# Two-layer kernel: the bias rows computed and stored before the latents, and feed-forwards started by channel blocks

## What was changed

The three bias matmuls stand ahead of the attention latents' products, in other PSUM banks (6, 7, 1), and ScalarE evicts them and issues their store right after it has scaled its share of `hT`, behind six small broadcast loads on the same queue. The feed-forward's start goes by channel blocks of 128: TensorE turns four token tiles of one channel block into one bank, VectorE scales the block (all of it; ScalarE had half), ScalarE makes the high half and VectorE the low half, and TensorE runs that block for three weight blocks at once. Post rows of tiles 4 to 7 stand between the first half's blocks on VectorE and ScalarE. In the second half a block's low half stands ahead of the next block's scaling.

```diff
--- before.py
+++ after.py
@@ -561,6 +561,14 @@
     mod_sum(pe, K, MODS[7], 0)
     B.until(0, V, "modulation 0")
 
+    pe.wait_ge(*D["hot"].at("hot"))
+    for i, o in enumerate(range(0, 1152, 512)):
+        n, b = min(512, 1152 - o), BIAS_BANK[i]
+        pe.wait_ge(*B.free(b))
+        mm = pe.matmul(bank(K, b)[0:8, 0:n], K.relb[0:33, :], K.oh[0:33, o:o + n], start=True, stop=True, skip_group_check=True)
+        B.until(b, S, ("bias", i))
+    mm.then_inc(*T.up("bias"))
+
     wa, la = ring_tile(K, "att a", 8, 256)
     wb, lb = ring_tile(K, "att b", 8, 200)
     pe.wait_ge(*la.at("att a"))
@@ -582,13 +590,6 @@
     for m in (1, 2):
         for n in range(16):
             lora_tensor(pe, K, m, n)
-    pe.wait_ge(*D["hot"].at("hot"))
-    for i, o in enumerate(range(0, 1152, 512)):
-        n = min(512, 1152 - o)
-        pe.wait_ge(*B.free(2 * i))
-        mm = pe.matmul(bank(K, 2 * i)[0:8, 0:n], K.relb[0:33, :], K.oh[0:33, o:o + n], start=True, stop=True, skip_group_check=True)
-        B.until(2 * i, S, ("bias", i))
-    mm.then_inc(*T.up("bias"))
     for i in range(len(ROW_STEPS) + 1):
         if i < len(ROW_STEPS):
             row_tensor(pe, K, ROW_STEPS[i], ROW_BANK[i])
@@ -596,6 +597,9 @@
             mod_sum(pe, K, ROW_STEPS[i - 1], ROW_BANK[i - 1])
         if round_beside(i) is not None:
             front_tensor(pe, K, 0, round_beside(i))
+
+
+BIAS_BANK = 6, 7, 1
 
 
 def round_beside(i):
@@ -1027,11 +1031,18 @@
     for k in SCALED_BY_ACT:
         s.activation(K.hT[:, k, :], K.hT[:, k, :], ACT.Identity, scale=K.AB[:, 0, k:k + 1],
                      bias=K.AB[:, 1, k:k + 1]).then_inc(*S.up(("hT", k)))
+
+    s.wait_ge(*T.at("bias"))
+    for i, o in enumerate(range(0, 1152, 512)):
+        n = min(512, 1152 - o)
+        s.activation(K.oh[0:8, o:o + n], bank(K, BIAS_BANK[i])[0:8, 0:n], ACT.Copy).then_inc(*S.up(("bias", i)))
     for g, (j, nm) in enumerate(((2, "mix_post_norm"), (5, "ffn_post_norm"))):
         s.dma_start((K.GB, K.GB2)[g], bcast(I["ada_b"][0:1, j * 1024:(j + 1) * 1024], 1024)).then_inc(*D["gb"].up(by=16))
         s.dma_start(K.nrow[:, g, :], bcast(I[nm][0:1, :], 1024)).then_inc(*D["gb"].up("gb", 16))
     s.dma_start(K.kvB, bcast(I["kv_norm"][0:1, :], 128)).then_inc(*D["m2"].up(by=16))
     s.dma_start(K.ikB, bcast(I["idx_k_norm"][0:1, :], 64)).then_inc(*D["m2"].up("m2", 16))
+    s.wait_ge(*S.own())
+    s.dma_start(K.vbd.ap(), K.oh[0:8, :].unsqueeze(1).to_broadcast([8, 128, 1152])).then_inc(*D["bias"].up("bias", 16))
     for t in range(NT):
         s.wait_ge(*T.at(("att", 1, t)))
         s.activation(K.att[:, t, 256:456], bank(K, 2 + (2 * t + 1) % 6)[:, 0:200], ACT.Copy).then_inc(*S.up(("att", 1, t)))
@@ -1049,13 +1060,6 @@
         low_scalar(s, K, m)
         for _ in range(steps):
             next(K.sums, None)
-
-    s.wait_ge(*T.at("bias"))
-    for i, o in enumerate(range(0, 1152, 512)):
-        n = min(512, 1152 - o)
-        s.activation(K.oh[0:8, o:o + n], bank(K, 2 * i)[0:8, 0:n], ACT.Copy).then_inc(*S.up(("bias", i)))
-    s.wait_ge(*S.own())
-    s.dma_start(K.vbd.ap(), K.oh[0:8, :].unsqueeze(1).to_broadcast([8, 128, 1152])).then_inc(*D["bias"].up("bias", 16))
     for i in range(len(ROW_STEPS) + 1):
         j = round_beside(i)
         if i < len(ROW_STEPS):
@@ -2471,38 +2475,102 @@
         return self.f0[p_, f_, s_] if f_ < 16 else self.f1[p_, f_ - 16, s_]
 
 
+
+
+
+TURN_BANKS = (1, 3, 5, 6, 7), (6, 7)
+
+
+def turn_block(pe, K, P, h, k, b):
+    for t in range(4 * h, 4 * h + 4):
+        if k == 0:
+            pe.wait_ge(*K.S.at(("normed", P.name, t)))
+        if t == 4 * h:
+            pe.wait_ge(*K.bank.free(b))
+        tr = pe.transpose(bank(K, b)[:, t % 4 * 128:t % 4 * 128 + 128], P.y[:, t, k * 128:(k + 1) * 128], K.ident)
+    tr.then_inc(*K.T.up(("turned block", P.name, h, k)))
+    K.turn_bank[P.name, h, k] = b
+    K.bank.until(b, K.V, ("scaled block", P.name, h, k))
+
+
 def ffn_start_tensor(pe, K, name, P):
-
-    for t in range(4):
-        post_turn(pe, K, P, t, (2 * t, 2 * t + 1))
-    channel_block(pe, K, name, 0, 0, (0,))
-    channel_block(pe, K, name, 1, 2, (0,))
-    post_turn(pe, K, P, 4, (6, 7))
-    channel_block(pe, K, name, 2, 4, (0,))
-    post_turn(pe, K, P, 5, (1, 3))
-    post_turn(pe, K, P, 6, (6, 7))
-    post_turn(pe, K, P, 7, (1, 3))
     for n in range(3):
-        channel_block(pe, K, name, n, 2 * n, (1,))
+        pe.wait_ge(*K.V.at(("cut", name, n)))
+    for h in range(2):
+        ahead = len(TURN_BANKS[h])
+        for k in range(ahead):
+            turn_block(pe, K, P, h, k, TURN_BANKS[h][k])
+        for n in range(3):
+            pe.wait_ge(*K.bank.free(2 * n + h))
+        for k in range(8):
+            pe.wait_ge(*K.V.at(("split", name, h, k)))
+            for n in range(3):
+                wh, wl = weight_pair(K, name, n)
+                mm = product3(pe, [bank(K, 2 * n + h)], (wh[:, k, :], wl[:, k, :]), [(K.hi[:, k, tokens(h)], K.lo[:, k, tokens(h)])],
+                              k == 0, k == 7)
+                if h and k == 7:
+                    mm.then_inc(*K.T.up(("used", name, n)))
+            if k + ahead < 8:
+                turn_block(pe, K, P, h, k + ahead, TURN_BANKS[h][k % ahead])
+
+
+def scaled_vector(v, K, P, h, k):
+    v.wait_ge(*K.T.at(("turned block", P.name, h, k)))
+    v.tensor_scalar(P.turned[:, k, tokens(h)], bank(K, K.turn_bank[P.name, h, k]), K.AB[:, P.a, k:k + 1],
+                    K.AB[:, P.b, k:k + 1] if P.b is not None else 0.0, MUL, ADD).then_inc(*K.V.up(("scaled block", P.name, h, k)))
+
+
+def low_vector(v, K, P, h, k):
+
+
+    if k == 0:
+        scaled_vector(v, K, P, h, 0)
+    if h == 0 and k < 7:
+        scaled_vector(v, K, P, h, k + 1)
+    v.wait_ge(*K.V.at(("scaled block", P.name, h, k)))
+    v.wait_ge(*K.S.at(("split", P.after, h, k)))
+    v.tensor_tensor(K.lo[:, k, tokens(h)], P.turned[:, k, tokens(h)], K.hi[:, k, tokens(h)].bitcast(F), SUB).then_inc(
+        *K.V.up(("split", P.after, h, k)))
+    if h == 1 and k < 7:
+        scaled_vector(v, K, P, h, k + 1)
+
+
+def high_scalar(s, K, P, h, k):
+    s.wait_ge(*K.V.at(("scaled block", P.name, h, k)))
+    s.activation(K.hi[:, k, tokens(h)], P.turned[:, k, tokens(h)], ACT.Copy).then_inc(*K.S.up(("split", P.after, h, k)))
 
 
 def ffn_start_vector(v, K, name, P):
     cut_to(v, K, name, 2)
-    for t in range(4):
-        post_out_vector(v, K, P, t)
-    v.wait_ge(*K.S.at(("turned out", name, 0)))
-    split_vector(v, K, name, P.turned, (0,))
-    tail_vector(v, K, P)
-    v.wait_ge(*K.S.at(("turned out", name, 1)))
-    split_vector(v, K, name, P.turned, (1,))
+    for k in range(8):
+        low_vector(v, K, P, 0, k)
+        if 1 <= k:
+            if k in (1, 2, 4, 6):
+                if k >= 4:
+                    post_mean2(v, K, P, k // 2 + 2)
+                post_mean(v, K, P, 4 + (1, 2, 4, 6).index(k))
+            if k in (2, 3, 5, 7):
+                post_sum(v, K, P, 4 + (2, 3, 5, 7).index(k))
+    for t in (6, 7):
+        post_mean2(v, K, P, t)
+    for k in range(8):
+        low_vector(v, K, P, 1, k)
 
 
 def ffn_start_scalar(s, K, name, P):
-    for t in range(4):
-        post_out_scalar(s, K, P, t)
-    split_scalar(s, K, name, P.turned, (0,))
-    tail_scalar(s, K, P)
-    split_scalar(s, K, name, P.turned, (1,))
+    for k in range(8):
+        high_scalar(s, K, P, 0, k)
+        if k in (1, 2, 4, 5):
+            post_square(s, K, P, 4 + (1, 2, 4, 5).index(k))
+        if k in (3, 4, 6):
+            post_square2(s, K, P, 4 + (3, 4, 6).index(k))
+        if k in (5, 7):
+            post_norm(s, K, P, 4 + (5, 7).index(k))
+    post_square2(s, K, P, 7)
+    for t in (6, 7):
+        post_norm(s, K, P, t)
+    for k in range(8):
+        high_scalar(s, K, P, 1, k)
 
 
 def ffn_tensor(pe, K):
```

## The computation

```python
def t5_bucket(rel): ...                       # 32 buckets of relative distance

def hybrid_layer(x, c, rel_bias, ...):        # first layer
    mod = jax.nn.silu(c) @ ada_w + ada_b      # six rows of 1024: sh_m, sc_m, g_m, sh_f, sc_f, g_f
    h = rms_norm(x, mix_pre_norm) * (1 + sc_m) + sh_m
    proj = h @ w_in                           # attention latents and the recurrent columns
    # in the attention: logits += rel_bias[t5_bucket(max(rel, 0))], per head
    ...
    mix = jnp.concatenate([y_att, y_rwkv], axis=-1) @ w_out
    x = x + g_m * rms_norm(mix, mix_post_norm)
    hf = rms_norm(x, ffn_pre_norm) * (1 + sc_f) + sh_f
    f = (jax.nn.silu(hf @ w_ffn_gate) * (hf @ w_ffn_up)) @ w_ffn_down
    return x + g_f * rms_norm(f, ffn_post_norm)

# second layer, feed-forward (D_FF_2 = 2816)
    h = h + _rmsnorm(mixed @ w_o[i], g_mix_post[i])
    u2 = _rmsnorm(h, g_ffn_pre[i])
    up = _causal_dwconv3(u2 @ w_ffn_up[i], conv_ffn_w[i]) + b_ffn_conv[i]
    f_gate, f_val = up[..., :D_FF_2], up[..., D_FF_2:]
    f = (jax.nn.gelu(f_gate, approximate=True) * f_val) @ w_ffn_down[i]
```

## The kernel as it stood

| | us |
|---|---|
| median of three runs | 3668.06 |
| lowest, highest | 3664.87, 3669.99 |
| the profiled execution | 3667.33 |
| its span | 3666.0 |
| TensorE (PE) busy | 3326.0 (91%) |
| VectorE (DVE) busy | 1788.4 (49%) |
| ScalarE (ACT) busy | 929.1 (25%) |
| mean granted TensorE clock | 0.962 |

### One profiled run, no edit

The page is one execution under the profiler, slowest core; times in us unless marked ns, Lnnn a source line. Parts: engine busy times, 40 slices in busy tenths (PEclk is TensorE's granted clock), DMA queues, the critical chain, the costliest instruction groups (busy, mean ns, idle before and its releaser), DMA issues.

```text
span 3666.0 us, 51056 instructions
## 1 busy us (share of the span) xinstructions
PE 3326.0 (91%) x21635; PEld 2585.0 (71%) x21650; DVE 1788.4 (49%) x2866; ACT 929.1 (25%) x1709; POOL 338.4 (9%) x277
## 2 busy tenths in 40 slices
PE   7982968888889899999999889999998999999998
PEld 6541757775557788888886556876676888878876
DVE  3472886664556322223544546322246444444656
ACT  2351623332544200001212435000015111111122
POOL 1000046773000000000000000000000000000000
PEclk9996978999999999999999999999999999999999
DMA  6225421101024111112330001111133111123434
GB/s 215 71 67 121 148 68 42 37 20 59 14 85 130 60 47 46 52 46 100 108 134 33 27 24 35 46 31 39 58 105 114 52 46 49 50 72 96 143 114 145
DMA packets 217380, 270.18 MB, mean 74 GB/s; under 512 B 11228, under 2 KB 176386, under 8 KB 216899
## 3 DMA queue, kind: packets, MB, share of 16 engines
q1 hardware_dynamic: 211851, 247.87, 21.2%
q10 hardware_dynamic: 3192, 11.17, 1.7%
q0 software_dynamic: 2112, 7.87, 0.6%
HBM read 232.80 MB, written 34.08 MB: 73 GB/s over the span
## 4 chain that ended last, share of the span: by engine, by line
PE 81%; DVE 10%; ACT 3%; another core or an unknown queue 2%; issue 2%; DMA 1%; POOL 1%; SPq 0%; DVEq 0%; ACTq 0%
PE psum L2111 18%; PE psum L2113 18%; PE psum L2115 18%; PE psum L532 5%; PE psum L3129 3%; PE psum L1297 2%; PE psum L2629 2%; PE psum L2950 2%; PE psum L2837 2%; PE psum L1861 1%; PE psum L2966 1%; DVE Lg L1955 1%; PE psum L648 1%; PE psum L1887 1%
## 5 line engine op out<-in xcount | busy, mean ns | idle before, releaser
L2111 PE MATMUL psum<-hT_hi,wcut_lo 128*128 128x512 f32 x1856 | 589.2, 394 | 16.8 <-DVE hT_lo L2150 16.8
L2113 PE MATMUL psum<-hT_hi,wcut_hi 128*128 128x512 f32 x1856 | 582.5, 391 | 0.0
L2115 PE MATMUL psum<-hT_lo,wcut_hi 128*128 128x512 f32 x1856 | 582.1, 391 | 0.0
L2111 PEld LDWEIGHTS psum<-hT_hi,wcut_lo 128*128 128x128 f32 x1856 | 350.5, 189 | 97.1 <-DVE hT_lo L2150 18.0
L2093 DVE CAST wcut_hi<-raw 128x1024 fp32r<-128x1024 f32 x256 | 177.0, 692 | 475.0 <-PE psum L2115 452.5
L2115 PEld LDWEIGHTS psum<-hT_lo,wcut_hi 128*128 128x128 f32 x1856 | 350.2, 189 | 73.4
L2113 PEld LDWEIGHTS psum<-hT_hi,wcut_hi 128*128 128x128 f32 x1856 | 350.2, 189 | 72.8
L2111 PE MATMUL psum<-wcut_hi,xcut_lo 128*128 128x512 f32 x1120 | 347.7, 392 | 17.6 <-DVE xcut_lo L2229 13.8
L2113 PE MATMUL psum<-wcut_hi,xcut_hi 128*128 128x512 f32 x1120 | 346.4, 391 | 0.0
L2115 PE MATMUL psum<-wcut_lo,xcut_hi 128*128 128x512 f32 x1120 | 346.3, 390 | 0.0
L1121 POOL TENSOR_TENSOR st<-st,nhalf 128x1 f32<-128x1 f32 (+3 forms) x77 | 60.8, 796 | 2816.3 <-DVE st L710 2816.3
(11 more groups left out here) (427 smaller groups left out, 4315.9 us busy)
## 6 DMA issues: line engine op xcount, KB each, us to landing
raw<-in_w_ffn_down SPq DMA_DIRECT2D x88, 512.0 KB, 3.6
raw<-in_w_ffn_up SPq DMA_DIRECT2D x66, 512.0 KB, 3.8
slot<-in_ada_w SPq DMA_DIRECT2D x24, 1024.0 KB, 11.7
raw<-in_w_in SPq DMA_DIRECT2D x28, 512.0 KB, 5.3
raw<-in_w_ffn_gate SPq DMA_DIRECT2D x22, 512.0 KB, 3.9
slot<-in_w_in SPq DMA_DIRECT2D x8, 1024.0 KB, 6.0
raw<-in_w_out SPq DMA_DIRECT2D x16, 512.0 KB, 3.8
x_one<-xrow SPq DMA_DIRECT2D x16, 512.0 KB, 2.8
```

The lines of the kernel that those rows point to most:

```text
L2111: pe.matmul(outs[i], al, bs[i][0], start=start, stop=False, skip_group_check=True)
L2113: pe.matmul(outs[i], ah, bs[i][0], start=False, stop=False, skip_group_check=True)
L2115: mm = pe.matmul(outs[i], ah, bs[i][1], start=False, stop=stop, skip_group_check=True)
```

## On the chip

Run time went down by 2.3%.

| | before | after |
|---|---|---|
| median, us | 3669.02 (4 runs) | 3585.03 (4 runs) |
| lowest, highest, us | 3664.87, 3680.65 | 3582.16, 3591.90 |
| profiled execution, us | 3667.33 | 3582.16 |
| its span, us | 3666.0 | 3580.9 |
| TensorE busy | 3326.0 | 3330.3 |

The ratio of after to before is 0.9769, with a 95% interval of 0.9742 to 0.9796: 84 us faster by the medians, 85.1 us by the spans. TensorE is busy for as long as before, within 4.3 us; what went is mostly time in which it waited.

What follows compares the result with a forecast made beforehand. The prediction saw TensorE held up by waits: for the ada_w load and bias eviction, and at the feed-forward starts. 76 us plus 18 us made 94 us, giving 3574 us, range 3556 to 3604.

Steps and rivals of the forecast that it cites:

- The main cause: Projection stage: the bias store slows loads issued beside it; issued near 50 us, the whole 69.6 us ada_w wait returns.
- Its size: Projection stage: 69.6 us for the load, 4.2 for the bias eviction, about 3 of slow clock; 76 us.
- the one beside the load: Projection stage, just before the pause: the bias eviction costs TensorE 4.2 us, expected back.
- The early place: DMA engines almost idle from 60 to 100 us; store ends near 135 us, before low-rank weights' first use at 147.
- The feed-forwards: Both feed-forward starts, begun by channel blocks: net 9 us gained at each, 18 us together.
- the front: First feed-forward's start: first half's first product about 1177.5 us instead of 1182.0, second half's near 1204 instead of 1216.2.
- The other side: Early store delays loads or ScalarE, pause moves to 60-150 us, feed-forward starts 8 us longer: about 3680 us; slower 0.04.

## Review

### Why the prediction was right in its main cause and wrong about the feed-forwards

- **The main cause.** The kernel became 84 us faster mainly because the store of the bias table no longer runs beside the loads of `ada_w`. Before, it was issued at 246.7 us and moved 4.7 MB from eight partitions until 343.9 us, and a weight load issued at 266.8 us landed only then, so that TensorE stood still for 69.6 us. With the bias part alone the kernel took 3590 us, where the kernel before took 3668; with the rows computed early and only the store left at its old place the 70 us pause was back (76.4 us); with half of the store there it was 33.1 us; and with the store at its old place but spread over sixteen partitions it was 25.7 us, and the kernel took 3623 us where the kernel before took 3662 on that chip. The prediction named this cause and it held.
- **Its size.** The forecast was 76 us (69.6 for the load, 4.2 for the eviction, 3 of a slow clock); the traces show 80.7. The term that was too small is the one beside the load. The prediction read TensorE as busy without a break until 274 us but for the 4.2 us; the trace has a wait of 5.4 us for a bank, too. With the bias matmuls gone TensorE begins the recurrent columns at 234.6 us instead of 246.7, 12.1 us earlier, since that wait and 2.5 us of matmuls left with the 4.2 us. A new wait of 3.7 us for a modulation row took part of it back. After the pause the products had run at the low clock (a run of 16 took 5.6 us instead of 3.7), which gave another 2.7 us; products at the low clock behind the old eviction (1.9 us) and behind the new wait (1.7 us) nearly cancel.
- **The early place.** The forecast that the DMA engines are idle there and that no early load would be missed held: no TensorE wait grew before 234 us. The first low-rank weights, loaded ahead of the store, landed at 73.0 us instead of 60.1 and were first used at 148.5 us (the prediction's 147 us is the score products just ahead of them). The store ended at 150.7 us rather than 135, which cost nothing. That estimate was short because the 60 GB/s it went by hold bytes of the loads, too: the store's packets took 93.5 us, some 50 GB/s, as they did at the old place (94.5 us), and began 8 us after the issue, when the six broadcast loads ahead of it on its queue were through.
- **The feed-forwards: the step that failed.** The forecast was 9 us at each start, 18 in all; the traces show 6.0 us gained at the first and 1.6 us lost at the second, and with the feed-forward part alone the time moved by no more than its interval (0.9973 to 1.0011). The prediction took what the second half's first product gains, less 3 us, for the gain of the whole stage: the front was forecast well, the end was not followed. Its sum came near (94 us, where the spans differ by 85.1) in part by luck, as the projection stage gave 4.7 us more than its term and the feed-forwards 13.6 us less. Distances from the row eviction ahead of it, in us:

| | first: before | after | second: before | after |
|---|---|---|---|---|
| first half's first product | 11.9 | 7.9 | 10.4 | 7.7 |
| second half's first product | 46.1 | 33.7 | 43.6 | 33.8 |
| fourth weight block's first product | 64.3 | 57.3 | 62.4 | 61.0 |

  The first half's first product comes 4.0 and 2.7 us earlier, where 4.5 were forecast; TensorE's first transposes now wait 3.6 us for the cut of the third weight block. The second half begins 12.5 and 9.8 us earlier, where 12 were forecast. In the first feed-forward it then lasts longer, 22.9 us instead of 18.2, since the transposes now stand between its blocks and more of it runs at the low clock (its first 5.7 us instead of 3.6): 4.7 us given back where 3 were forecast; in the second it is 4.0.

  What the forecast left out is the fourth weight block. Before, the three blocks ended one after the other, and the cut of the next weight ran behind the second and third. Begun by channel blocks, all three end within the last nine products. In the first feed-forward the cut comes at once and TensorE waits 0.7 us. In the second VectorE works 2.6 us on a convolution first, and TensorE waits 4.4 us, after which a pair of products takes 1.05 us where it takes 0.62 at the full clock. Those slow products cost 2.9 us, and so the 1.4 us that the second feed-forward has gained at its fourth block's first product become a loss. With that cut moved ahead of the convolution the wait fell to 0.7 us and the stretch to the last turning of rows from 811.7 to 806.1 us, so the second feed-forward's loss is this order of VectorE's work, shown by the run; with it mended the stage is 4.0 us shorter than before, still under half of the 9.

  The first feed-forward has gained 7.0 us at its fourth block and 6.0 at its end: 1.6 us are lost to products at the low clock behind a wait of 2.0 us that both kernels have, and 0.6 are gained elsewhere. Two kernels with the old starts, that with the bias part alone among them, show the same slow products there, so it is not the new starts that bring them about.
- **The other side.** The strongest way to a slower kernel, in which the pause only moves to 60 to 150 us, did not happen: the weights wanted early had landed or were wanted after the store's end.

### What to carry to other kernels

When one engine stands still for a load that usually lands in a few microseconds, look at what else the DMA engines carry at that time and at their busy share: a share of a half with few GB/s, as here, can be a transfer that uses only some of them. Move such a transfer to where nothing waits, or spread it over more partitions; here the first was worth 78 us and the second 39 us, and computing its data earlier gained 0.5 us without that. When blocks that ended in turn are made to end together, follow what came behind the first of them, above all the work of another engine that its end released.

### What the runs showed of the hardware

- A store from eight partitions keeps the DMA engines half busy (0.50 at 60 GB/s in the kernel before), one of the same bytes from sixteen fully busy (1.01); its packets then took 47.6 us instead of 94.5. The Trainium skill, "DMA: Bandwidth & Descriptors", section "Rules for kernel authors", states that an outermost dimension under 16 "confines the whole DMA to at most c engines", with c its size. The traces agree: half of the sixteen engines' time from eight partitions, all of it from sixteen.
- Loads of another queue land late beside such a store: 256 KB row loads after 5.8 to 31.6 us, where the changed kernel's took 4.6 to 7.4, and the load of `ada_w` after up to 77.1 us. Even issuing took longer: from the third row load on, the sync engine spent 4.4 to 5.3 us on an issue instead of about 0.45. Beside the store from sixteen partitions the row loads were as late (13.4 to 30.7 us); what changes is how long the store lasts. In each of the five traces with a store at the old place (all of it, from eight or sixteen partitions, or half) the load that TensorE waits for landed within 6 us of the store's last packet. The Trainium skill, "DMA: Bandwidth & Descriptors", section "Queues, rings and completion order", states that an engine takes turns between queues by whole packets. The landing times fit that, though no run here tells it from other ways of sharing: a packet of the store (4.6 KB) took a median 0.69 us, one of the loads (1 KB) 0.05 us.
- One and the same wait need not end alike. Behind a wait of TensorE's of 2.0 us in the first feed-forward, which all eight traces have, five show 7 or 8 products of 0.63 us, the low clock, instead of 0.39, and three none (in the changed kernel's the granted clock is 0.66 from 1595 to 1600 us, and 1.6 us are lost). Behind a wait of 3.2 us ahead of the second feed-forward it is three of eight, those with the new starts. This makes steps of 1 to 2 us between the traces, also in stages that no edit touched; what decides it is open.
- The granted clock of TensorE can fall for some 100 us with no long pause ahead of it (in the 20 us ahead, no wait over 0.9 us). First two windows of the kernel with the store alone left late, then the same stretch of the kernel before:

```profile
860.00:880.00 20.00, 17.03 (x276) 13.05 (x270) 6.64 (x12) 3.39 (x6) 4.41 (x4) 0.61 0.62 209
880.00:900.00 20.00, 11.41 (x84) 7.03 (x82) 4.88 (x10) 3.02 (x5) 6.35 (x5) 0.59 0.12 43
```

```profile
860.00:880.00 20.00, 15.92 (x354) 11.61 (x348) 9.94 (x17) 4.79 (x9) 6.62 (x5) 1.00 0.61 191
880.00:900.00 20.00, 11.81 (x26) 5.57 (x27) 5.24 (x9) 3.77 (x7) 4.17 (x3) 0.74 0.21 74
```

  The program is the same in this stretch; between the levels of 1.2 and 2.4 GHz the mean is 0.61 and 0.59 there, against 1.00 and 0.74, and that execution took 13 us longer from its mark at 433 us to the one at 1183 us. The profiled execution with the weight cut moved ahead showed the same fall (0.74 and 0.59 from 780 to 820 us) and lost 11 us. What brings it about is open.
